# A second expert's first tile made amid routing, and weights split one slot earlier

## What was changed

Slot 1 becomes the second expert's first tile. Like slot 0 it takes its rows from the records of the first eleven token tiles. GpSimd gathers them behind slot 0's; TensorE turns them and makes the up products between the last routing products and the control words; ScalarE rounds the second expert's weights before the control words are known. Where the second expert has under 128 tokens in the eleven tiles, later positions are moved up, as was done for the first. The control words count from slot 2. At each slot the split now follows the word of the slot after it, so an expert's half is overwritten beside the last slot that used it.

```diff
-SLOTS = (2 * NT + (NE + 1) * (P - 1)) // P
+SLOTS = 2 * NT // P + NE + 1
# GpSimd
                     gather(0)
+                    pool.wait_ge(S["a_done"], 4 * TF - 1)
+                    gather(1)
                 for t in range(lo, hi):
                     file_rows(t, n)
...
-            for t in range(1, AHEAD):
+            for t in range(2, AHEAD):
                 gather(t)
# ScalarE
             e_silu(0, 0)
+            act.wait_ge(S["lt_done"], TT)
+            act.wait_ge(S["wts0"], 32)
+            cut_hi(0, 0)
             e_ht_hi(0, 0)
+            e_x(1, 1)
+            act.wait_ge(S["wts1"], 32)
+            cut_hi(0, 1)
...
             act.wait_ge(S["ctl_done"], 1)
+            act.wait_ge(S["wts2"], 32)
+            cut_hi(0, 2)
...
             def e_words(s):
-                return (act.value_load(ctrl[0:1, ds(C_NEXT + s, 1)], min_val=0, max_val=EW),
-                        act.value_load(ctrl[0:1, ds(C_EXP + s, 1)], min_val=0, max_val=NE - 1))
+                t = min(s + 1, SLOTS - 1)
+                return (act.value_load(ctrl[0:1, ds(C_NEXT + t, 1)], min_val=0, max_val=EW),
+                        act.value_load(ctrl[0:1, ds(C_EXP + t, 1)], min_val=0, max_val=NE - 1))
...
-                            act.wait_ge(S["gu_done"] if c < UP_CUTS else S["dn_done"], s if c < UP_CUTS else s + 1)
+                        act.wait_ge(S["gu_done"] if c < UP_CUTS else S["dn_done"], s + 1 if c < UP_CUTS else s + 2)
# TensorE
+            def up_second_hi(lo, hi):
+                if lo == 0:
+                    pe.wait_ge(S["rl_evac"], TT)
+                    pe.wait_ge(S["xgt_evac"], 4)
+                for k in range(lo, hi):
+                    pe.wait_ge(S["hi_split"], PIECES + k + 1)
+                    pe.matmul(pbig[:, 6, :], xgH[1][:, k, :], WH[:, k * 2 * DE:(k + 1) * 2 * DE], start=(k == 0), stop=False)
+            def up_second_lo():
+                pe.wait_ge(S["xgt_lo"], 4)
+                for k in range(KD):
+                    pe.matmul(pbig[:, 6, :], xgL[1][:, k, :], WH[:, k * 2 * DE:(k + 1) * 2 * DE], start=False, stop=False)
+                for k in range(KD):
+                    pe.wait_ge(S["lo_split"], PIECES + k + 1)
+                    mm = pe.matmul(pbig[:, 6, :], xgH[1][:, k, :], WL[:, EW + k * 2 * DE:EW + (k + 1) * 2 * DE], start=False, stop=(k == KD - 1))
+                mm.then_inc(S["gu_done"], 1)
...
+            second_turn(0)
             e_hturn(0, 0)
+            second_turn(1)
+            up_second_hi(0, KD // 2)
             pe.wait_ge(S["words_set"], 1)
...
             e_down(0, 0, EW, 0, 0)
+            up_second_hi(KD // 2, KD)
+            up_second_lo()
...
-            e_turn(1, 1)
-            now = None
-            for s in range(1, FULL - 1):
+            e_turn(2, 2)
+            e_hturn(1, 1)
+            now = (0, 1, EW)
+            for s in range(2, FULL - 1):
                 now = e_step(s, s % RING, now)
# VectorE
-            now = e_words(0)
             e_x_lo(1, 1)
-            e_cut(0, *now, (0, 1))
-            for s in range(1, FULL - 1):
+            for c in range(UP_CUTS):
+                cut_lo(0, EW, 1, c)
+            now = e_words(1)
+            e_h(1, 1)
+            e_sum(0, 0)
+            e_x_lo(2, 0)
+            e_ht(1, 1)
+            cut_lo(0, EW, 1, UP_CUTS)
+            e_cut(1, *now, (0, 1))
+            for s in range(2, FULL - 1):
                 now = e_step(s, s % RING, now)
```

More of the change, by code:

```diff
@@ L44 @@
 FULL = 2 * NT // P
-GAP = 960
+GAP = 944
 WORDS = 5
@@ L220, in hybrid_kernel @@
         slotc = sb("slotc", [P, 1])
-        te = sb("te", [P, 6, NE])
+        te = sb("te", [P, 8, NE])
         tei = sb("tei", [P, 2, NE], I32)
-        wv = sb("wv", [P, 12])
+        wv = sb("wv", [P, 16])
         wvi = sb("wvi", [P, 2], I32)
         words_f = sb("words_f", [P, WORDS])
-        extra = sb("extra", [P, 1])
+        extra = sb("extra", [P, 2])
         wr_sb = sb("wr_sb", [P, KD, 32])
@@ L272, in hybrid_kernel, with turn_bank @@
         NC = 12
+        def turn_bank(s, n):
+            return ((2, 3), (3, 7), (4, 5))[min(s, 2)][n]
         def early(t, n=2):
@@ L445, in _ @@
                     sp.wait_ge(S["tab_early"], 16 * 2 * FIRST_TOK)
-                    sp.dma_start(tab[:, 0:1, :], table[:, 0:1, :]).then_inc(S["tab_first"], 16)
+                    firsts = [t[:, 0:2 * TT, :].rearrange("p (e c) w -> p e c w", e=2)[:, :, 0, :] for t in (tab, table)]
+                    sp.dma_start(*firsts).then_inc(S["tab_first"], 16)
             weights(1)
@@ L535, in _ @@
                 pool.iota(row[:, 1:TT], [[P, TF]], base=LAST, channel_multiplier=1).then_inc(S["consts"], 1)
-            pool.iota(slotc[:, :], [[0, 1]], base=0, channel_multiplier=1, allow_small_or_imprecise_dtypes=True).then_inc(S["consts"], 1)
+            pool.iota(slotc[:, :], [[0, 1]], base=-2, channel_multiplier=1, allow_small_or_imprecise_dtypes=True).then_inc(S["consts"], 1)
             def file_rows(t, batch):
@@ L551, in fetch @@
             def fetch(t):
-                if t == 1:
+                if t == 2:
                     pool.wait_ge(S["tab_first"], 32)
@@ L557, in fetch @@
                     pool.wait_ge(S["tab_ready"], 16)
-                col = pool.value_load(ctrl[0:1, C_COL + t:C_COL + t + 1], min_val=0, max_val=REC * (COLS - 1)) if t else 0
+                col = pool.value_load(ctrl[0:1, C_COL + t:C_COL + t + 1], min_val=0, max_val=REC * (COLS - 1)) if t > 1 else t * TT * REC
                 pool.tensor_copy(recs[:, t, :], tab[:, :, :].rearrange("p c w -> p (c w)")[:, ds(col, REC)]).then_inc(S["rec_set"], 1)
@@ L563, in gather @@
                 r, q = t % RING, t % 4
-                if t:
+                if t > 1:
                     fetch(t)
@@ L572, in gather @@
                     pool.wait_ge(S[f"as{q}"], 16 * (t // 4) - 16)
[L573 to L577, removed]
+                at = recs_u[:, t, TOKEN:TOKEN + 1] if t > 1 else tab.bitcast(U32)[:, t * TT, TOKEN:TOKEN + 1]
+                pool.indirect_dma_start(xg[r][:, :], None, x2D if t > 1 else x2D[0:LAST + (FIRST_TOK - 1) * P, :],
+                                        bass.IndirectOffsetOnAxis(ap=at, axis=0)).then_inc(S[f"gat{q}"], 16)
+                if t < 2:
+                    fetch(t)
             for n, (lo, hi) in enumerate(BATCHES):
@@ L921, in e_x @@
                     act.wait_ge(S["xgt_done"], 2 * s + n + 1)
-                    act.activation(xgH[b][:, 4 * n:4 * n + 4, :], pbig[:, (4 if s else 2) + n, :].rearrange("p (a m) -> p a m", a=4), ACT.Copy).then_inc(S["xgt_evac"], 1)
+                    act.activation(xgH[b][:, 4 * n:4 * n + 4, :], pbig[:, turn_bank(s, n), :].rearrange("p (a m) -> p a m", a=4), ACT.Copy).then_inc(S["xgt_evac"], 1)
             def e_silu(s, b):
@@ L927, in e_silu @@
                     act.wait_ge(S["h_done"], s)
-                else:
-                    act.wait_ge(S["rec_set"], 1)
+                if early(s):
+                    act.wait_ge(S["rec_set"], s + 1)
                 act.activation(sl[:, :], pbig[:, 6 if s else 0, 0:DE], ACT.Silu, scale=recs[:, s, ROOT:ROOT + 1]).then_inc(S["sl_done"], 1)
@@ L963, in _ @@
             e_silu(0, 0)
-            e_ht_hi(0, 0)
+            for b in range(2):
+                act.wait_ge(S[f"x2_st{b}"], 32 * (TF // 2) + 64 * (1 - b))
+            act.wait_ge(S["lt_done"], TT)
+            act.wait_ge(S["wts0"], 32)
+            cut_hi(0, 0)
+            e_ht_hi(0, 0)
+            e_x(1, 1)
+            act.wait_ge(S["idx_done"], len(BATCHES))
+            act.wait_ge(S["rl_done"], TT)
+            act.wait_ge(S["wts1"], 32)
+            cut_hi(0, 1)
+            act.wait_ge(S["tab_in"], 16 * 2 * (TT - FIRST_TOK))
             act.wait_ge(S["ctl_done"], 1)
+            act.wait_ge(S["wts2"], 32)
+            cut_hi(0, 2)
             def e_square(s, b, r):
@@ L987, in e_cut @@
                         act.wait_ge(S[f"wts{c}"], e * 16 + 32)
-                        if not early(s, 1):
-                            act.wait_ge(S["gu_done"] if c < UP_CUTS else S["dn_done"], s if c < UP_CUTS else s + 1)
+                        act.wait_ge(S["gu_done"] if c < UP_CUTS else S["dn_done"], s + 1 if c < UP_CUTS else s + 2)
                         act.wait_ge(S["ctl_done"], 1)
@@ L1000, in e_act @@
                 e_ht_hi(s, b)
-                if before is not None:
-                    e_cut(s - 1, *before, (2,))
+                e_cut(s - 1, *before, (2,))
                 e_cut(s, *now, (0, 1))
@@ L1010, in e_square_half, with e_last @@
                                accum_out=ess_half[:, n:n + 1]).then_inc(S["half_sq"], 1)
-            def e_last(s, before):
+            def e_last(s):
                 b = s % 2
                 e_silu(s, b)
-                e_cut(s - 1, *before, (2,))
                 e_square(s - 2, b, (s - 2) % RING)
@@ L1028, in e_rest @@
                 if s + 1 == SLOTS:
-                    e_last(s, before)
+                    e_last(s)
```

(58 more changed lines are left out.)

## The computation

```python
xp = xp + mp                                   # mixer and residual
pg = softmax(x @ w_rg); g_idx = argmax(pg)      # one group of four
le = (x @ w_re).reshape(nt, 4, 4)
top_w, top_i = top_k(softmax(le[rows, g_idx]), 2)   # two experts of that group
h = silu(x @ w_gate[e]) * (x @ w_up[e])         # 1024 -> 256, for each expert e
out = sum over the two experts of weight * (h @ w_down[e])
y = rmsnorm(xp + out) * norm_final
```

## Where the time went without the edit

| | |
|---|---|
| time, median of three | 836.5 us |
| profiled execution: its time, its span | 836.47 us, 834.7 us |
| TensorE matmul busy | 785.5 us (94% of the span) |
| VectorE busy | 596.6 us (71%) |
| ScalarE busy | 413.3 us (50%) |
| GpSimd busy | 324.2 us (39%) |
| SiLU of a slot (line 930), one for each slot | x40 |
| weight split, rounded part (line 912) | 80.4 us, x128 |
| weight split, remainder (line 1926) | 86.2 us, x128 |

### Profiler output for the unedited kernel

One profiled execution on the slowest core, in us unless ns is written; L12 is line 12 of the kernel. 1 busy time (PEld: TensorE's weight loads), 2 busy tenths in 40 slices (PEclk: granted clock), 3 DMA queues, 4 the chain that ended last, 5 costly groups with the idle time before them and its releaser, 6 DMA issues.

```text
span 834.7 us, 15253 instructions
## 1 busy us (share of the span) xinstructions
PE 785.5 (94%) x4234; PEld 618.5 (74%) x4234; DVE 596.6 (71%) x1129; ACT 413.3 (50%) x770; POOL 324.2 (39%) x416
## 2 busy tenths in 40 slices
PE   6999989999999999999848999999999999999983
PEld 4888866656777878787637888888888888878762
DVE  7998789995533455547746688678876788876853
ACT  7557752125426444342415566546665466565631
POOL 3920011011000003205343577766666666666432
PEclk9999999999999999999988999999999999999996
DMA  8564316898724234243447578676855768776731
GB/s 310 162 232 173 110 31 228 189 172 225 285 88 151 108 121 136 92 152 95 152 168 228 177 273 282 198 259 216 309 197 195 279 243 304 274 267 201 270 96 79
DMA packets 57401, 161.29 MB, mean 193 GB/s; under 512 B 21584, under 2 KB 26192, under 8 KB 50640
## 3 DMA queue, kind: packets, MB, share of 16 engines
q1 hardware_dynamic: 34032, 112.99, 41.4%
q0 software_dynamic: 22976, 47.05, 16.3%
q10 hardware_dynamic: 288, 0.03, 0.0%
HBM read 129.06 MB, written 62.40 MB: 229 GB/s over the span
## 4 chain that ended last, share of the span: by engine, by line
PE 43%; DVE 3%; issue 3%; DVEq 1%; ACT 1%; ACTq 1%; POOL 0%; POOLq 0%
PE pbig L1321 8%; PE pbig L1322 8%; PE pbig L1325 8%; PE pbig L1340 4%; PE pbig L1342 4%; PE pbig L1341 4%; PE pbig L1294 4%; PE pbig L1333 1%; PE pbig L1310 0%; DVE WL L1926 0%; DVE hh L1779 0%; ACT WH L912 0%; ACT xgH L922 0%; DVEq L2026 0%; PE pbig L1259 0%
## 5 line engine op out<-in xcount | busy, mean ns | idle before, releaser
L1321 PE MATMUL pbig<-WH,xgH 128*128 x312 | 128.0, 410 | 1.5 <-ACT xgH L922 1.5
L1322 PE MATMUL pbig<-WL,xgH 128*128 x312 | 124.0, 397 | 0.0
L543 POOL DMA_INDIRECT records<-rec,at_rec x34 | 34.8, 1023 | 197.8 <-DVEq L1919 188.6
L1241 PE MATMUL pbig<-w2H,ysH 128*128 128x512 f32 x256 | 105.2, 411 | 0.0
L1242 PE MATMUL pbig<-w2L,ysH 128*128 128x512 f32 x256 | 100.7, 393 | 0.0
L1243 PE MATMUL pbig<-w2H,ysL 128*128 128x512 f32 x256 | 100.4, 392 | 0.0
L607 POOL DMA_INDIRECT x_sums<-xg,recs x36 | 72.2, 2005 | 41.2 <-DVE xg L2023 35.7
L1926 DVE SCALAR_TENSOR_TENSOR WL<-WR,gf_p,WH 128x512 f32 (+1 forms) x128 | 86.2, 748 | 0.1
L912 ACT ACTIVATE WH<-WR,gf_p 128x512 f32 (+1 forms) x128 | 80.4, 711 | 1.6
L1325 PE MATMUL pbig<-WH,xgL 128*128 x312 | 79.1, 396 | 0.0
L2023 DVE SCALAR_TENSOR_TENSOR xg<-pbig,recs,xg 128x1024 f32<-128x1024 f32 x39 | 50.0, 1281 | 30.6 <-PE pbig L1342 30.6
(11 more groups left out here) (334 smaller groups left out, 1715.4 us busy)
## 6 DMA issues: line engine op xcount, KB each, us to landing
WR<-in_w_gu SPq DMA_DIRECT2D x32, 1024.0 KB, 7.0
WR<-in_w_dn SPq DMA_DIRECT2D x16, 1024.0 KB
xT<-in_x_cols SPq DMA_DIRECT2D x16, 512.0 KB, 3.7
low<-in_x_rows SPq DMA_DIRECT2D x16, 512.0 KB, 4.5
U<-in_x_rows SPq DMA_DIRECT2D x16, 512.0 KB, 5.1
x_mid<-x SPq DMA_DIRECT2D x16, 512.0 KB, 2.9
x_sums<-x SPq DMA_DIRECT2D x16, 512.0 KB, 4.0
w<-in_w_out SPq DMA_DIRECT2D x1, 4096.0 KB, 13.8
```

Of the source, the lines that this page charges most:

```text
L1241: pe.matmul(pbig[:, n, :], ysH[b][:, k, :], w2H[n][:, k, :], start=(k == 0), stop=False)
L1321: pe.matmul(pbig[:, 6, :], xgH[b][:, k, :], WH[:, ds(off + k * 2 * DE, 2 * DE)], start=(k == 0), stop=False)
L1322: pe.matmul(pbig[:, 6, :], xgH[b][:, k, :], WL[:, ds(low_ + k * 2 * DE, 2 * DE)], start=False, stop=False)
```

## Forecast, written ahead of the run

TensorE was taken to bound the kernel from slot 2 on, starving before that. 836.5 us less 9.5, with up to 1 us clock gain and 1 us load cost cancelling, gave 827.0 us, between 825.2 and 830.5.

## Measured

Faster: a run takes 0.62% less time than it did.

The changed kernel takes 830.5 us (median of five, 829.6 to 834.24) against 836.25 us before (834.86 to 837.61): a ratio of 0.9938, 95% interval 0.9917 to 0.9960. It is faster by about 5.7 us, where 9.5 us were forecast. Single executions scatter by several microseconds, so the profiles are used for where the time went and the ratios for how much.

The account below looks back on a forecast made before the run.

Parts of the forecast that it names:

- from slot 2 on TensorE has no gap: From slot 2 on, TensorE bounds the kernel: a routed slot costs 9.47 us with no gap.
- the table would come no later: Before slot 2's gather: filing records and loading the table are not delayed; only control words come an estimated 1 us later.
- 9.5 us, with the two corrections cancelling: Slot 2's up products start some 9.5 us earlier, about 442 instead of 451.37; clock gain and load cost cancel.
- a full clock there: In the stretch before slot 2, TensorE no longer idles and runs at full clock, worth up to 1 us.
- a weight load beside the gather: Next expert's weights load from about 435 us while slot 2's rows are gathered; 1 us taken off.
- VectorE is the tightest part: After the control words, VectorE's remainders of slot 1 and eight weight pieces end at 438 to 439, as slot 2's rows land.
- Splitting weights a slot earlier only adds slack: From slot 2 on, where TensorE is already full, the earlier weight split only adds slack; no time gain counted.
- The way to end slower: Second expert has under 128 early tokens; padding adds a 9.47 us slot, ending near 837.5 to 838.5; slower overall: 0.04.

## Afterwards

### Why the prediction was right in its direction and too large

**The cause of the gain.** The kernel went from 836.25 to 830.5 us. Slot 1's turn, up products and weight split were moved out of the queue behind the record table into time in which TensorE idled: slot 2's remainder products followed the last routing product by 29.5 us instead of 34.7. With only the earlier split, and slot 1 left where it was, the kernel took 834.46 us, a ratio of 0.9979; with both parts it is 0.9938. So the larger part of the gain came with slot 1, as forecast, and a smaller one with the split.

**What bounds the kernel, and what the change does not delay.** It was said that from slot 2 on TensorE has no gap and that the table would come no later. Both held but for the stall below: the gather that ends the wait was issued 13.9 us after the last routing product before and 14.2 us after. The control words came 0.6 us later by the same measure and held nobody up.

**The step that failed: "9.5 us, with the two corrections cancelling".** Slot 2's first up product was to start where slot 1's had, 9.5 us earlier; a full clock there was to give up to 1 us, and a weight load beside the gather to take 1 us. The term and both corrections were mis-sized: slot 2's products came 5.2 us sooner after routing.

- The 9.5 us ran from slot 1's first up product to slot 2's, and contained slot 1's sixteen products, most of them at the lower level of the clock (granted 0.50 from 441.9 to 445 us): 5.49 us from 441.88 to 447.37, against 3.84 us for slot 2's. The change does not remove that loss, it passes it on: slot 2's sixteen now take 5.67 us (445.77 to 451.44). Between remainder products the old queue held only 455.21 - 447.37 = 7.84 us for slot 1. The forecast that TensorE, no longer idle, would run here at the full clock and gain up to 1 us was wrong: it waited 3.02 us for slot 2's rows, and its granted clock was 0.50 from 443 to 446 us.
- The next expert's load beside the gather was put at 1 us. It cost 2.2 us: 6.7 us from issue to turn instead of 4.5. With the load held back until the rows had landed, the gather took 4.6 to 4.7 us and the kernel 827.35 and 828.18 us, ratios of 0.9898 and 0.9904. In the old kernel the load waited for slot 1's rows and then for the second expert's split, and began at 445.12 us, behind the turn; the changed one still waits for slot 1's rows, but these now land before the table exists, and the split is made earlier, so nothing keeps the load off slot 2's gather. The Trainium skill's page "DMA: Bandwidth & Descriptors" (Queues, rings and completion order) states that each transfer engine takes turns between the queues that have work for it; by that rule a gather and a load on two queues slow each other, and the trace agrees.

7.84 - 2.2 - 0.2 (the gather's later issue behind the routing product) leaves 5.4 us; 5.2 us were measured.

Behind slot 2 the forecast put everything at nothing. In the profiles a new stall took 2.1 us and the end became 3.8 us shorter, and neither was foreseen: without the shorter end the change would have missed by more.

**"VectorE is the tightest part".** Its remainders of slot 1 and of eight weight pieces were to end at 438 to 439 us, just as slot 2's rows land. They ended at 438.9 us as estimated, but they bound nothing: TensorE finished slot 1 at 439.8 us and then waited for slot 2's rows until 442.85.

**"Splitting weights a slot earlier only adds slack".** Wrong twice. Alone it made the kernel faster by 0.2%, chiefly at the end, which took 24.7 us instead of 26.6; the wait for the last slot's gating fell from 3.02 to 1.86 us. With slot 1 moved, the second expert has only one tile left in the sequence, so two splits follow each other in neighbouring slots, and TensorE loses 2.1 us near 485 us. With the load for the second of these cut to a fraction the stall stayed (VectorE's remainders, 2.28 and 5.38 us, stand ahead of the gating). With VectorE's remainders cut instead it stayed as well: ScalarE waited 0.84 us for the load, and VectorE stood idle for 1.85 us ahead of the gating, for which the profile names no cause. So neither alone is what keeps it, and what would end it is open.

**The other side.** The way to end slower was a second expert with too few early tokens, whose padding would cost one slot more. No slot was added (40 SiLUs as before), so this did not come true.

**What stays open.** The end after the last slot's remainder products is 3.8 us shorter in the profile. All profiles of kernels with the earlier split show a shorter wait there (1.36 to 1.86 us instead of 3.02), but the kernel before was profiled once, and why its last SiLU came late was not found. About half of the 3.8 us came only with slot 1 moved: in all six such profiles the last down products ran at the full clock, and with the split alone at 0.66 of it. Why is open. Nor was it found why slots in the middle take 9.43 us in the changed kernel and 9.47 us with the split alone.

### What to carry to other kernels

When a tile is made earlier, look at every wait that used its arrival as a sign that something else may start: here the wait that kept the weight load off the gather became empty, and cost 2 us. Price such a move from one steady event to the same event of the next tile, so that losses which pass on to the next tile (a low clock after a wait) are not counted as gains. When work is taken from the middle of a sequence, check the neighbours that move together: two weight splits one slot apart came with a stall of 2.1 us that splits two slots apart had not shown.

### What the runs showed of the hardware

TensorE's clock at the same place differs between executions of one kernel: with the load held back, the granted clock behind the wait for slot 2's rows was 1.00 from 440 to 446 us in one profile (wait 1.76 us) and 0.50 from 448 to 451 us in the other (a wait of 1.42 us for the rows, then 1.61 us ahead of the first up product). Slot 2's remainder products followed routing by 26.0 us in the first and by 28.9 us in the second. The Trainium skill's page "TensorE: Matmul & The Clock Gate" (What's actually happening) states that the number of products made at the low clock varies from run to run of one kernel; these two profiles agree. The place made 2.9 us between them, where six executions of that kernel lay up to 6.7 us apart (823.43 to 830.17 us).
